# A hybrid decoder layer on eight cores: another order of loads and work at the start, at the change of halves of the output projection, and pool sums on GpSimd

## The chip, the cores and the metric

The kernel runs on the 8 cores of one Trainium2 chip. A core has five engines with instruction streams of their own: TensorE (PE; its weight loads are listed as PEld), VectorE (DVE), ScalarE (ACT), GpSimd (POOL) and SyncE (SP). Transfers are issued from SyncE's and from GpSimd's queue and run on the core's 16 DMA engines; GpSimd's also turn f32 into bf16 on the way, and add to what stands in memory. The metric is device microseconds of the slowest core; every core has the same program and its own 2048 tokens.

## What is computed

Each core takes 2048 tokens x of 2048 channels, half a sequence. The reference, cut:

```python
h = rmsnorm(x, norm_pre)
xa, ga, u, vb, gb, q, gc = split_cols(h @ w_in)            # 7 x 1024 columns
ya = pool_mixer(xa, w_pool, scale) * silu(ga)              # windows 2, 4, 8, 16; 4 groups of 256
yb = spatial_gating(u, vb, ...) * silu(gb)                 # chunks of 128 tokens, 8 heads
yc = memory_cross_attention(q, k_m, v_m) * silu(gc)        # 4 heads, 256 memory tokens
y  = concat([rmsnorm(ya, g_a), rmsnorm(yb, g_b), rmsnorm(yc, g_c)])
x  = x + rmsnorm(y @ w_out, norm_post)
```

The pool mixer takes, for each channel, the mean over the last 2, 4, 8 or 16 tokens less the token itself, and maps each group of 256 channels by a 256x256 matrix.

## The kernel before

A Python planner (`Prog`) writes an instruction list for each engine in the order in which the program text names the operations, and finds the semaphore waits from what each reads and writes. Engines and queues work their lists strictly in order, so the order of the text is the order of the work around the change.

Tokens are handled in four blocks of 512 (`tb`). x stands in memory transposed, as 16 pieces of 1 MB (four a block, `load_x`), each with four of the 16 channel tiles k. Piece rows are 8 KB in a partition, except for block 1, whose pieces go into free parts of the h buffer in runs of 2 KB. `w_d` holds the weights as f32 chunks of 128x2048; `load_group` loads four chunks (0.5 MB each as bf16) into a half of a ring of 8 slots. `proj` multiplies one slot (128 columns) by a block: 16 products of 128x128 by 128x512, one for each k, into one of the 7 free PSUM banks (`bank`, least recently used first; `release` gives held ones back).

The first group, A0, holds the first pool channels (slots 0 and 1) and their gates (2 and 3). Blocks 0 and 1 start raw: `x_raw` multiplies x by the norm's weight and casts it, ScalarE squares x in halves of pieces (`sq0`, `sq1`), TensorE sums the squares by a product with ones (`sm0`, `sm1`), `rstd_bc` makes the reciprocal root, and the evictions from PSUM multiply by it (`xa_evict` with raw, `gate_evict`). Later uses of the block need `x_norm`, which writes h again with the root in it. `norm_halo` and `a_halo` do the same for the 16 tokens ahead of the core's own.

In the old start SyncE issues parameters (`cp`), halo (`xh`), the four pieces of block 0 and two small tables. GpSimd's queue waits for the third piece and then loads A0. Block 1's x waits for A0's third chunk; the pool weights wait for the third piece of block 1 and stand ahead of A1 on GpSimd's queue. Block 0 is multiplied slot by slot, with the evictions and the pool chain of each; block 1 quarter by quarter, four slots side by side. Then `unit(1, 0, ...)` and `stream(1, 1, ...)` (group A1 for blocks 0 and 1), `stream(0, 2, ...)` and so on; the dictionaries say after which step of k other work is put in. `a_chain` makes the sliding sums of one 128-channel tile: for group 1 two adds of 512 columns (line 639), a combination (645) and small edge operations, all on VectorE. `pool_part` multiplies by the pool weights and makes y; `pair_ss` adds two squares on GpSimd (555).

The output projection comes last: 16 token rows of 128, in two halves (7 rows, then 9), each over four column blocks `db` and three branches `br` (in the order 0, 2, 1), eight products each (`o_mm`, `o_evict`). Its weights (1 MB of bf16 for a db and br, two chunks) go through six slots by `o_slot`; `load_wo` issues the next. `by_branch` does a list of rows by columns, a `unit` one row with all three branches. `final` normalizes a row in half 0 (line 1258) and adds it to the output in memory, where `copy_x` has put x before; it issues on GpSimd's queue, as the weights do. Half 1 does the same for its first five rows; for the last four `load_xrow` loads x into a row buffer that is done with, and `quarter` adds it and stores through SyncE. Row buffers 0 to 6 lie over the old h; 7 and 8 lie in parts of y that are used up, in pieces of 256 f32.

## Time and profile before

| | us |
|---|---|
| median of three runs (1257.85 to 1285.99) | 1285.12 |
| the profiled execution | 1259.11 |
| its span, slowest core (core 6; cores 1253.1 to 1257.5) | 1257.5 |
| TensorE busy | 1216.6 (97%) |
| VectorE, ScalarE, GpSimd busy | 533.4, 442.2, 164.1 |

TensorE is the engine that is hardly ever idle. What the profile calls idle before an instruction is the time in which its engine did nothing, with the engine or transfer whose end let it go on. The span is from the first instruction to the last, so what lies outside it is 1.6 us here.

### The profile page before, as it was taken

The page shows a single profiled execution, that of the slowest core. Times are in us where ns is not written, and L with a number is a line of the kernel's source. Part 1 is how long each engine was busy: PE and PEld are TensorE (multiplying, and loading weights), DVE is VectorE, ACT ScalarE, POOL GpSimd, SP SyncE. Part 2 cuts the span into 40 slices and gives each one's busy share as a digit, 9 for nine tenths or more (in the row PEclk, how much of TensorE's full clock was granted, in tenths as well). Part 3 has the DMA queues.
Part 4 walks back from the last instruction along what each step waited for, and adds up shares of the span by engine and source line. Part 5 has one row for each costly group of instructions (what it writes and reads, how often), then busy time and mean ns, then how long its engine had stood idle before and what let it go on. Part 6 is the DMA issues. An engine that isn't in the chain of part 4 may idle for free.

```text
span 1257.5 us, 17343 instructions; the slowest of 8 cores (1253.1 to 1257.5 us)
## 1 busy us (share of the span) xinstructions
PE 1216.6 (97%) x6088; PEld 574.1 (46%) x6210; DVE 533.4 (42%) x896; ACT 442.2 (35%) x811; POOL 164.1 (13%) x208
## 2 busy tenths in 40 slices
PE   4999999999999999999999999999999999999996
PEld 1444455444444444444444444444444444434443
DVE  2686664456444444443222233232233237222366
ACT  3566622223555455553222222222232222222222
POOL 0000221101011111111001010101010112112021
PEclk9999999999999999999999999999999999999999
DMA  8974399320313040304005249947282669994299
GB/s 194 207 226 134 53 163 155 60 41 3 65 43 62 1 68 1 67 2 67 1 1 84 50 67 179 159 65 129 45 158 38 101 101 153 155 161 60 42 176 259
DMA packets 32757, 119.39 MB, mean 95 GB/s; under 512 B 3296, under 2 KB 9696, under 8 KB 29024
## 3 DMA queue, kind: packets, MB, share of 16 engines
q0 software_dynamic: 22480, 76.03, 38.1%
q1 hardware_dynamic: 10192, 42.25, 13.2%
q8 instruction: 51, 0.84, 0.3%
q14 instruction: 34, 0.28, 0.1%
HBM read 164.93 MB, written 29.36 MB: 155 GB/s over the span
## 4 chain that ended last, share of the span: by engine, by line
PE 90%; DMA 5%; DVE 2%; issue 2%; ACT 1%; SPq 0%; DVEq 0%; POOL 0%; ACTq 0%; POOLq 0%
PE ps L382 89%; DMA arena<-wst 4%; DMA arena<-xT 1%; PE ps L965 1%; DVE arena L479 0%; DVE arena L1258 0%; DVE arena L639 0%; DVE arena L1225 0%; DVE arena L645 0%; PE ps L562 0%; SPq L386 0%; DVE arena L1293 0%; DVE arena L660 0%; ACT L593 0%; ACT arena L612 0%
## 5 line engine op out<-in xcount | busy, mean ns | idle before, releaser
L382 PE MATMUL ps<-arena 128*128 128x512 bf16 (+3 forms) x5800 | 1210.9, 367 | 31.3 <-ACT arena L453 14.4
L382 PEld LDWEIGHTS ps<-arena 128*128 128x128 bf16 x5922 | 561.1, 98 | 665.2 <-issue 42.6
L1225 DVE SCALAR_TENSOR_TENSOR arena<-ps,arena 128x512 f32<-128x512 f32 x128 | 95.7, 750 | 165.4 <-PE ps L382 161.7
L537 ACT ACTIVATE arena<-arena 128x512 bf16<-128x512 f32 x96 | 68.8, 716 | 248.0 <-DVE arena L1114 173.7
L1229 ACT ACTIVATE ps<-arena 128x512 f32<-128x512 f32 x64 | 38.5, 601 | 222.9 <-PE ps L382 144.9
L389 POOL DMA_DIRECT2D arena<-wst x120 | 66.8, 571 | 329.2 <-PE ps L382 299.8
L1108 DVE SCALAR_TENSOR_TENSOR arena<-ps,arena 128x512 f32<-128x512 f32 x32 | 24.0, 751 | 155.4 <-PE ps L382 63.8
L555 POOL TENSOR_TENSOR arena<-arena 128x512 bf16<-128x512 bf16 x28 | 34.7, 1240 | 366.4 <-ACT arena L540 273.1
L593 ACT ACTIVATE arena<-ps 128x512 f32<-128x512 f32 x60 | 35.2, 596 | 125.2 <-PE ps L382 125.0
L639 DVE TENSOR_TENSOR arena<-arena 128x514 f32<-128x514 f32 (+5 forms) x72 | 55.2, 766 | 50.2 <-ACT arena L612 45.2
L540 ACT ACTIVATE arena<-arena 128x512 bf16<-128x512 f32 x96 | 58.8, 613 | 0.0
L572 POOL TENSOR_TENSOR arena<-arena 128x512 f32<-128x512 f32 (+2 forms) x28 | 32.3, 1155 | 180.7 <-ACT arena L540 178.7
L1042 DVE BATCH_NORM_STATS2 arena<-ps 128x6 f32<-128x512 f32 x32 | 22.3, 697 | 65.9 <-PE ps L382 63.1
L1222 ACT ACTIVATE arena<-ps,arena 128x512 f32<-128x512 f32 x64 | 43.5, 682 | 15.9 <-PE ps L382 12.2
L479 DVE SCALAR_TENSOR_TENSOR arena<-arena 128x512 bf16<-128x512 f32 x64 | 46.3, 787 | 0.8 <-ACT arena L448 0.8
L911 DVE CAST arena<-ps 128x512 bf16<-128x512 f32 x32 | 22.1, 691 | 47.4 <-PE ps L382 43.2
L453 ACT ACTIVATE arena<-arena 128x1024 bf16<-128x1024 f32 (+1 forms) x37 | 36.7, 1032 | 14.1 <-PE ps L382 11.3
L979 DVE TENSOR_TENSOR arena<-ps,arena 128x512 f32<-128x512 f32 x32 | 20.6, 686 | 45.7 <-PE ps L382 45.7
L612 ACT COPY arena<-ps 128x512 f32<-128x512 f32 x28 | 16.3, 580 | 47.1 <-PE ps L562 35.1
L1238 POOL TENSOR_TENSOR arena<-arena 128x512 f32<-128x512 f32 x15 | 19.2, 1280 | 85.0 <-ACT ps L1229 83.3
L1258 DVE SCALAR_TENSOR_TENSOR arena<-arena 128x2048 f32<-128x2048 f32 x12 | 29.6, 2471 | 1.2
L940 ACT ACTIVATE ps<-ps,arena 128x256 f32<-128x256 f32 x64 | 28.5, 445 | 3.2
(78 smaller groups left out, 425.5 us busy)
## 6 DMA issues: line engine op xcount, KB each, us to landing
arena<-wst POOLq DMA_DIRECT2D x120, 512.0 KB, 13.5
arena<-xT SPq DMA_DIRECT2D x16, 1024.0 KB, 11.3
out<-arena POOLq DMA_DIRECT2D x12, 1024.0 KB, 14.9
arena<-x SPq DMA_DIRECT2D x4, 1024.0 KB, 17.9
out<-arena SPq DMA_DIRECT2D x16, 256.0 KB, 9.1
arena<-memT SPq DMA_DIRECT2D x2, 1024.0 KB, 6.1
arena<-norm_post SPq DMA_DIRECT2D x1, 1024.0 KB, 9.8
arena<-poolw_l POOLq DMA_DIRECT2D x1, 512.0 KB, 7.6
```

The source lines that it names most:

```text
L382: return lambda e: e.matmul(out, lhsT=lhsT, rhs=rhs, start=start, stop=stop)
L389: return P.op("pool", lambda e: e.dma_start(out=out, in_=in_), reads, writes, waits, dma_sem=sem)
L453: P.op("act", lambda e: e.activation(out=sqx[si][:, 0:n].rearrange("p (k t) -> p k t", k=k), in_=src, func=AF.Square), reads=[Ms], writes= ...
L479: P.op(eng, lambda e: e.scalar_tensor_tensor(out=hT[:, k, tb * 512:(tb + 1) * 512], in0=x_v(tb, k // 4)[:, k % 4, :], scalar=cp[:, CP_GPRE ...
L537: P.op("act", lambda e: e.activation(out=yT[:, c, tb * 512:(tb + 1) * 512], in_=tmp[ti][:], func=AF.Copy, scale=cp[:, CP_GBR + c:CP_GBR + ...
L540: P.op("act", lambda e: e.activation(out=sq[si][:], in_=tmp[ti][:], func=AF.Square), reads=[M_tmp[ti]], writes=[M_sq[si]])
L555: P.op("pool", lambda e: e.tensor_tensor(out=sqp[:], in0=sq[0][:], in1=sq[1][:], op=ALU.add), reads=[M_sq[0], M_sq[1]], writes=[M_sqp])
L593: P.op("act", lambda e: e.activation(out=tmp[ti][:], in_=psb(b), func=AF.Silu), reads=[bk(b)], writes=[M_tmp[ti]])
L639: P.op(eng if lvl == 0 else "dve", lambda e, cur=cur, dst=dst, lo=lo, sh=sh: e.tensor_tensor(out=dst[:, lo:528], in0=cur[:, lo:528], in1=c ...
L1222: P.op("act", lambda e: e.activation(out=ra, in_=pv, func=AF.Identity, scale=sc(c)), reads=[bk(b), ("rbr", br)], writes=[row_M(i, db)])
L1225: P.op("dve", lambda e: e.scalar_tensor_tensor(out=ra, in0=pv, scalar=sc(c), in1=ra, op0=ALU.mult, op1=ALU.add), reads=[bk(b), ("rbr", br) ...
L1229: P.op("act", lambda e: e.activation(out=asrow(i, psb(b)), in_=ra, func=AF.Square, accum_out=sc(ST_SO + t * 4 + db)), reads=[row_M(i, db)] ...
```

## The change

Three places are changed.

The start. Weights of A0 are packed by k: chunk pc holds k 4pc to 4pc+3 of all four slots (`ringK`, `w_slot`). The first x piece is issued ahead of parameters and halo. A0 waits for nothing, block 1's x neither; pool weights and A1 wait for block 1's second piece. TensorE does 22 products on zeros. Block 0 goes by quarters, four slots side by side in four held banks. The halo's steps are put between the quarters, its product for A0 and the pool chains behind block 1. Eight casts of block 1 stand ahead of the evictions of block 0. Block 1 begins with its first two quarters for slots 0 and 1, then for 2 and 3; the other two quarters go four slots side by side. Norms of block 0 come a quarter later than before.

Blocks 0 and 1 of group A1. The sliding adds (`a_lv`) go on GpSimd, the rest of the chain (`a_fin`) stays on VectorE, at other places; the Silu of the four raw gates (`gate_act`) comes later, in one run.

The output projection. Slots are taken in another order; in half 0 the third column block is done by columns for branches 0 and 2, and what is left row by row, with the stores of rows 3 to 6 between the weight loads; half 1 begins with three free row buffers (row 9 is new, in pieces of 128 f32), takes rows 0 to 5 after them, and starts with four rows by columns. The rows of tokens copied ahead are split as 5, 4 and 3.

The diff, cut (the host's packing by k, and where `proj` and `a_halo` take their slot from `w_slot`, are left out):

```diff
+    def w_slot(s, k):
+        return ringK[:, k, s, :] if kmaj[0] and s < 4 else ring[:, s, k, :]
...
+    P.op("dve", lambda e: e.memset(sqx[1][:, 0:512], 0.0), writes=[M_sqx[1]])
...
+    x0 = [load_x(0, 0)]
     dma_sp(cp[:], cp_d, writes=["cp"], sem="d_c0")
     dma_sp(xh[:].rearrange("p k t -> p (k t)"), xhT_d, writes=["xh"], sem="d_c1")
-    x0 = [load_x(0, pc) for pc in range(4)]
+    x0 += [load_x(0, pc) for pc in range(1, 4)]
     dma_sp(cinv[:].rearrange("p g t -> p (g t)"), cinv_d, writes=["cinv"], sem="d_c2")
     dma_sp(ident[:], ident_d, writes=["ident"], sem="d_c3")
-    load_group(("A", 0), waits=[x0[2]])
+    for pc in range(4):
+        dma_pool(ringK[:, pc * 4:pc * 4 + 4].rearrange("p k s c -> p (k s c)"), w_d[CH[("A", 0, pc)]],
+                 writes=[M_ring(pc)], sem=f"d_w{pc}")
...
-    def a_chain(g, cc, tb, eng="dve"):
+    def a_lv(g, cc, tb, eng="dve"):
...
+    def a_chain(g, cc, tb):
+        if g:
+            a_lv(g, cc, tb)
+        a_fin(g, cc, tb)
+
+    def a_fin(g, cc, tb):
...
+    def gate_mul(tb, dc, b, ts):
+        P.op("dve", lambda e: e.tensor_tensor(out=tmp[ts + dc][:], in0=psb(b), in1=rst[tb][:], op=ALU.mult),
+             reads=[bk(b), M_rst[tb]], writes=[M_tmp[ts + dc]])
+
+    def gate_act(i):
+        P.op("act", lambda e: e.activation(out=tmp[i][:], in_=tmp[i][:], func=AF.Silu),
+             reads=[M_tmp[i]], writes=[M_tmp[i]])
...
-    norm_halo()
+    x1 = [load_x(1, pc) for pc in range(4)]
+    dma_pool(poolw[:].rearrange("p g c d -> p (g c d)"), poolw_d, writes=[M_T], sem="d_c4", waits=[x1[1]])
+    load_group(("A", 1))
+
+    P.group("pe", [mm(psb(7), ones[:], sqx[1][:, 0:512], True, True) for _ in range(22)],
+            reads=[M_sqx[1], "ones"], writes=[bk(7)])
     sq0, sm0 = block_sums(0)
-    for i in range(8):
-        sq0(i)
-        x_raw(0, 2 * i)
-        x_raw(0, 2 * i + 1)
-        if i:
-            sm0(i - 1)
-    sm0(7)
-    x1 = [load_x(1, pc, waits=[wtok[("A", 0, 2)]] if pc == 0 else ()) for pc in range(4)]
-    dma_pool(poolw[:].rearrange("p g c d -> p (g c d)"), poolw_d, writes=[M_T], sem="d_c4", waits=[x1[2]])
-    load_group(("A", 1))
-
+    sq1, sm1 = block_sums(1)
+    bs0 = [bank(True) for _ in range(4)]
+    for pc in range(4):
+        sq0(2 * pc)
+        for k in range(pc * 4, pc * 4 + 4):
+            x_raw(0, k)
+        sq0(2 * pc + 1)
+        if pc == 0:
+            halo_sq()
+        if pc == 1:
+            halo_norm()
+        for s in range(4):
+            proj(s, 0, bs0[s], range(pc * 4, pc * 4 + 4))
+            if s > 1:
+                sm0(2 * pc + s - 2)
+        if pc == 0:
+            halo_rstd()
+
+    for k in range(8):
+        x_raw(1, k)
     for s in range(4):
-        b = bank()
-        proj(s, 0, b)
-        if s < 2:
-            a_halo(0, s)
-            xa_evict(0, s, 0, b, True)
-            a_chain(0, s, 0)
-        else:
-            if s == 3:
-                for k in range(4):
-                    x_raw(1, k)
-            gate_evict(0, s - 2, b, True, 0)
-
-    sq1, sm1 = block_sums(1)
+        (xa_evict if s < 2 else gate_mul)(*((0, s, 0, bs0[s], True) if s < 2 else (0, s - 2, bs0[s], 0)))
+    release(*bs0)
     bs = [bank(True) for _ in range(4)]
-    for pc in range(4):
-        if pc:
-            for k in range(pc * 4, pc * 4 + 4):
-                x_raw(1, k, "dve" if k % 4 < 2 else "act")
-            sm1(2 * pc - 2)
-            sm1(2 * pc - 1)
+    for p in range(2):
+        sq1(2 * p)
+        sq1(2 * p + 1)
+        for pc in range(2):
+            for s in range(2 * p, 2 * p + 2):
+                proj(s, 1, bs[s], range(pc * 4, pc * 4 + 4))
+            if p == 0 and pc == 1:
+                sm1(0)
+                sm1(1)
+        if p == 0:
+            for k in range(4):
+                x_norm(0, k)
+    sm1(2)
+    sm1(3)
+    for pc in range(2, 4):
+        for k in range(pc * 4, pc * 4 + 4):
+            x_raw(1, k, "dve" if k % 4 < 2 else "act")
         sq1(2 * pc)
         sq1(2 * pc + 1)
-        for k in range(pc * 4, pc * 4 + 4):
+        for k in range(pc * 4 - 4, pc * 4):
             x_norm(0, k)
         for s in range(4):
             proj(s, 1, bs[s], range(pc * 4, pc * 4 + 4))
+            if s > 1:
+                sm1(2 * pc + s - 2)
+    for k in range(12, 16):
+        x_norm(0, k)
     for pc in range(4):
         load_x(2, pc, waits=[wtok[("A", 1, 2)]] if pc == 0 else ())
     for pc in range(2):
         load_x(3, pc)
     P.op("dve", lambda e: e.tensor_scalar(out=poolw[:, 0], in0=poolw[:, 0], scalar1=0.5, scalar2=None,
                                           op0=ALU.mult), reads=[M_T], writes=[M_T])
-    sm1(6)
-    sm1(7)
+    for cc in range(2):
+        a_halo(0, cc)
+        a_chain(0, cc, 0)
...
     unit(1, 0, {0: [C(xa_evict, 0, cc, 1, bs[cc], True) for cc in range(2)] + [gates1],
-                2: N(1, 0, 3), 3: [C(pp, 0, 0)], 4: N(1, 3, 6) + [C(a_chain, 0, cc, 1) for cc in range(2)],
-                6: N(1, 6, 9) + [C(a_chain, 1, 0, 0), C(sq2, 0), C(sq2, 1)],
+                2: [C(a_lv, 1, 0, 0, "pool")] + N(1, 0, 3) + [C(gate_act, i) for i in range(4)], 3: [C(pp, 0, 0)],
+                4: [C(a_fin, 1, 0, 0), C(a_lv, 1, 1, 0, "pool")] + N(1, 3, 6) + [C(a_chain, 0, cc, 1) for cc in range(2)],
+                6: N(1, 6, 9) + [C(sq2, 0), C(sq2, 1)],
                 7: [C(sm2, 0), C(sq2, 2), C(sm2, 1), C(sq2, 3)]}, False)
     stream(1, 1, {0: [C(sm2, 2), C(sq2, 4)], 1: [C(sm2, 3), C(sq2, 5)], 2: [C(sm2, 4), C(sq2, 6)],
-                  4: [C(a_chain, 1, 1, 0), C(sm2, 5), C(sq2, 7)], 6: [C(sm2, 6)], 7: [C(sm2, 7)],
+                  4: [C(a_fin, 1, 1, 0), C(sm2, 5), C(sq2, 7)], 6: [C(sm2, 6)], 7: [C(sm2, 7)],
                   8: [C(pp, 0, 1)]}, 9)
     sq3, sm3 = block_sums(3)
-    stream(0, 2, {0: [C(pp, 1, 0)], 1: [C(a_chain, 1, 0, 1)], 3: [C(a_chain, 1, 1, 1)], 5: [C(sq3, 0)], 6: [C(sq3, 1)],
+    stream(0, 2, {0: [C(a_lv, 1, 0, 1, "pool")], 2: [C(pp, 1, 0), C(a_fin, 1, 0, 1), C(a_lv, 1, 1, 1, "pool")],
+                  5: [C(sq3, 0)], 6: [C(sq3, 1)],
                   7: [C(sm3, 0)],
-                  8: [C(sm3, 1), C(sq3, 2)], 9: [C(sq3, 3)], 10: [C(sm3, 2)], 11: [C(pp, 1, 1)], 12: [C(sm3, 3)]})
+                  8: [C(sm3, 1), C(sq3, 2)], 9: [C(sq3, 3)], 10: [C(sm3, 2), C(a_fin, 1, 1, 1)], 11: [C(pp, 1, 1)],
+                  12: [C(sm3, 3)]})
     for pc in range(2, 4):
         load_x(3, pc)
     load_mem()
...
     stream = [(half, db, br) for half in range(2) for db in range(4) for br in BRO]
-    o_slot = [i % 5 for i in range(12)] + [2, 3, 5, 4, 0, 1, 2, 3, 5, 4, 0, 1]
...
 
-    XC = [(0, 7), (7, 10), (14, 16)]
...
+    T1 = {i: 7 + p for p, i in enumerate(ordr)}
 
     def tok_of(half, i):
         return i if half == 0 else T1[i]
+
+    def row_c(i, n=1):
+        return (0, 256, 384, 4 * n) if i == 9 else ((i - 7) * 8, 0, 256, 2 * n)
 
     def row_ap(i, db):
         if i < 7:
             return rows[i][:, db, :]
-        c0 = (i - 7) * 8 + db * 2
...
+
+    def step(half, db, i, br):
+        o_mm(half, db, i, br)
+        o_evict(half, db, i, br)
...
 
     by_branch(0, 0, list(range(7)), True)
-    for db in range(1, 3):
-        by_branch(0, db, [0, 1], False)
-        for i in range(2, 5):
-            unit(0, db, i)
-        by_branch(0, db, [5, 6], True)
-    by_branch(0, 3, [0, 1], False)
+    by_branch(0, 1, [0, 1], False)
+    for i in range(2, 5):
+        unit(0, 1, i)
+    by_branch(0, 1, [5, 6], True)
+    for br in (0, 2):
+        for i in range(7):
+            step(0, 2, i, br)
+        load_wo(1)
+    late_cols = [(2, 1), (3, 0), (3, 2), (3, 1)]
+    for db, br in late_cols:
+        for i in range(2):
+            step(0, db, i, br)
     final(0, 0)
-    unit(0, 3, 2)
-    final(0, 1)
-    unit(0, 3, 3)
-    load_wo(1)
-    final(0, 2)
-    unit(0, 3, 4)
-    final(0, 3)
-    unit(0, 3, 5)
-    final(0, 4)
-    unit(0, 3, 6)
-    final(0, 5)
+    for i in range(2, 6):
+        step(0, 2, i, 1)
+        step(0, 3, i, 0)
+        if i < 4:
+            final(0, i - 1)
+        step(0, 3, i, 2)
+        if i == 3:
+            load_wo(1)
+        step(0, 3, i, 1)
+    for db, br in late_cols:
+        step(0, db, 6, br)
+        load_wo(1)
+        if db == 2:
+            final(0, 3)
+        elif br != 1:
+            final(0, 4 + br // 2)
     final(0, 6)
-    load_wo(3)
     for db in range(2):
-        by_branch(1, db, ordr[:2], False)
-        for i in ordr[2:7]:
+        m = 4 - 2 * db
+        by_branch(1, db, ordr[:m], False)
+        for i in ordr[m:7]:
             unit(1, db, i)
         by_branch(1, db, ordr[7:], True)
     seq = [(0, 2), (1, 2), (2, 2), (3, 2), (0, 3), (4, 2), (1, 3), (2, 3), (5, 2), (3, 3), (4, 3), (6, 2),
```

## Rows read from the trace of the kernel before

**Rows 1.** Busy time by stretch, core 6; PEclk is the granted clock.
```profile
0.00:25.20 25.20, 8.41 (x32) 1.60 (x33) 8.21 (x22) 11.52 (x14) 2.69 (x8) 1.00 0.85 205
25.20:29.40 4.20, 4.17 (x10) 1.50 (x11) 0.00 (x0) 0.00 (x0) 0.00 (x0) 1.00 1.04 147
...
60.00:110.00 50.00, 45.57 (x240) 20.44 (x244) 39.16 (x63) 32.58 (x44) 4.37 (x3) 1.00 0.64 192
...
200.00:1045.00 845.00, 840.44 (x4256) 402.01 (x4340) 316.63 (x548) 286.27 (x540) 95.77 (x124) 1.00 0.39 66
...
1104.00:1113.80 9.80, 7.55 (x34) 2.92 (x32) 1.83 (x3) 2.10 (x4) 3.71 (x4) 1.00 1.03 160
1113.80:1118.10 4.30, 4.16 (x11) 1.55 (x13) 0.75 (x1) 0.72 (x2) 0.00 (x0) 0.62 1.03 166
```

**Rows 2.** Timeline of all engines, 0 to 48 us: start, duration, what.
```profile
1.96 2.60 SPq L386 DMA_DIRECT2D arena<-xT  x4
...
7.17 0.58 PE L382 MATMUL ps<-arena 128*128 128x16 bf16 x16 [7.17 <-ACT arena L453]
...
9.53 1.68 DVE L475 TENSOR_SCALAR arena<-arena 128x512 bf16<-128x512 f32 x4 [0.51 <-DMA arena<-xT]
...
16.84 2.48 POOL L389 DMA_DIRECT2D arena<-wst  x4 [16.14 <-DMA arena<-xT]
...
25.23 21.12 PE L382 MATMUL ps<-arena 128*128 128x512 bf16 x114 [2.46 <-DMA arena<-wst]
...
47.80 0.54 POOL L389 DMA_DIRECT2D arena<-poolw_l  x1 [28.47 <-DMA arena<-xT]
```

**Rows 3.** DMA queues at 9:16, 20:33, 36:48 us: packets, MB, engines' share.
```profile
q1 hardware_dynamic: 305, 2.21, 98.9%
...
q0 software_dynamic: 530, 1.97, 105.6%
...
q1 hardware_dynamic: 1883, 3.76, 96.8%
```

**Rows 4.** DMA queues at 1229:1233 us, x rows beside stores.
```profile
q0 software_dynamic: 89, 0.71, 88.1%
q1 hardware_dynamic: 93, 0.09, 12.9%
```

**Rows 5.** The page, DMA issues: KB each, us from issue to landing.
```profile
arena<-poolw_l POOLq DMA_DIRECT2D x1, 512.0 KB, 7.6
```

**Rows 6.** Timeline of all engines, 56 to 112 us.
```profile
60.21 1.28 ACT L446 ACT_TABLE_LOAD   x1 [2.73 <-PE ps L382]
...
65.38 1.28 ACT L662 ACT_TABLE_LOAD   x1 [2.47 <-DVE arena L660]
...
68.70 20.02 PE L382 MATMUL ps<-arena 128*128 128x16 bf16 x102 [1.26 <-ACT arena L612]
...
101.59 1.47 POOL L555 TENSOR_TENSOR arena<-arena 128x512 bf16<-128x512 bf16 x1 [7.16 <-PE ps L382]
102.16 1.45 DVE L645 SCALAR_TENSOR_TENSOR arena<-arena 128x512 bf16<-128x512 f32 x1
...
104.69 2.75 PE L382 MATMUL ps<-arena 128*128 128x512 bf16 x12 [0.38 <-DVE arena L479]
...
106.72 0.69 DVE L645 SCALAR_TENSOR_TENSOR arena<-arena 128x512 bf16<-128x512 f32 x1
...
108.49 3.18 PE L382 MATMUL ps<-arena 128*128 128x512 bf16 x14 [1.05 <-DVE arena L479]
```

**Rows 7.** Timeline of TensorE, 1103 to 1130 us.
```profile
1113.89 16.31 PE L382 MATMUL ps<-arena 128*128 128x512 bf16 x65 [2.04 <-DMA arena<-wst]
```

**Rows 8.** Timeline of GpSimd, 1000 to 1257 us.
```profile
1067.06 3.63 POOL L389 DMA_DIRECT2D arena<-wst  x6
```

**Rows 9.** Timeline of VectorE, 1185 to 1258 us.
```profile
1237.39 1.41 DVE L1293 SCALAR_TENSOR_TENSOR arena<-arena 128x512 f32<-128x512 f32 x2 [4.24 <-DMA arena<-x]
```

**Rows 10.** DMA queues at 1209:1211.5 us, a store in 1 KB packets.
```profile
q0 software_dynamic: 456, 0.47, 124.6%
```

More of the change, by code:

```diff
@@ L309, in M_ring, with M_slot @@
         return Mem((RG + s * 4 * KB, 4 * KB))
+    kmaj = [True]
+    def w_slot(s, k):
+        return ringK[:, k, s, :] if kmaj[0] and s < 4 else ring[:, s, k, :]
+    def M_slot(s, ks=range(16)):
+        return Mem(*[(RG + k * KB + s * 256, 256) for k in ks]) if kmaj[0] and s < 4 else M_ring(s)
     M_tmp = [Mem((o_tmp[i], 2 * KB)) for i in range(2)]
@@ L482, in x_norm, with halo_sq, halo_rstd, halo_norm @@
             reads=[x_M(tb, k // 4, k % 4, 1), M_rst[tb], "cp"], writes=[M_hT(tb, [k])])
-    def norm_halo():
+    def halo_sq():
+        P.op("act", lambda e: e.activation(out=sqh[:], in_=xh[:], func=AF.Square), reads=["xh"], writes=[M_tmp[3]])
+    def halo_rstd():
         b = bank()
-        si = sq_op(xh[:], "xh", 256, 16)
-        P.group("pe", [mm(psb(b, 0, 16), ones[:], sqx[si][:, k * 16:(k + 1) * 16], k == 0, k == 15)
-                       for k in range(16)], reads=[M_sqx[si], "ones"], writes=[bk(b)])
+        P.group("pe", [mm(psb(b, 0, 16), ones[:], sqh[:, k, :], k == 0, k == 15) for k in range(16)],
+                reads=[M_tmp[3], "ones"], writes=[bk(b)])
         rstd_bc(b, 16, rsh[:], "rsh")
+    def halo_norm():
         P.op("dve", lambda e: e.tensor_tensor(
@@ L522, in proj @@
     def proj(slot, tb, b, ks=range(16)):
-        P.group("pe", [mm(psb(b), ring[:, slot, k, :], hT[:, k, tb * 512:(tb + 1) * 512], k == 0, k == 15)
-                       for k in ks],
-                reads=[M_ring(slot), M_hT(tb, ks)], writes=[bk(b)])
+        P.group("pe", [mm(psb(b), w, hT[:, k, tb * 512:(tb + 1) * 512], k == 0, k == 15)
+                       for k, w in [(k, w_slot(slot, k)) for k in ks]],
+                reads=[M_slot(slot, ks), M_hT(tb, ks)], writes=[bk(b)])
     late = []
@@ L599, in a_halo @@
         bh = bank()
-        P.group("pe", [mm(psb(bh, 0, 16), ring[:, r0 + cc, k, :], hTh[:, k, :], k == 0, k == 15)
-                       for k in range(16)], reads=[M_ring(r0 + cc), "hTh"], writes=[bk(bh)])
+        P.group("pe", [mm(psb(bh, 0, 16), w, hTh[:, k, :], k == 0, k == 15)
+                       for k, w in [(k, w_slot(r0 + cc, k)) for k in range(16)]],
+                reads=[M_slot(r0 + cc), "hTh"], writes=[bk(bh)])
         P.op("act", lambda e: e.copy(out=xa[g % 2][cc][:, 0:16], in_=psb(bh, 0, 16)),
@@ L612, in xa_evict @@
             P.op("act", lambda e: e.copy(out=X_[:, 16:528], in_=psb(b)), reads=[bk(b)], writes=[MX])
-    def a_chain(g, cc, tb, eng="dve"):
+    def a_lv(g, cc, tb, eng="dve"):
+        X_, w, sh, lvl = xa[g % 2][cc], 2 << g, 1, 0
+        cur, Mc = X_, M_xa[g % 2][cc]
+        while sh < w:
+            lo = 16 - (w - 2 * sh)
+            dst, Ms = s_[lvl % 2], M_s[lvl % 2]
+            P.op(eng, lambda e, cur=cur, dst=dst, lo=lo, sh=sh: e.tensor_tensor(
+                out=dst[:, lo:528], in0=cur[:, lo:528], in1=cur[:, lo - sh:528 - sh], op=ALU.add),
+                reads=[Mc], writes=[Ms])
+            cur, Mc = dst, Ms
+            sh *= 2
+            lvl += 1
+    def a_chain(g, cc, tb):
[3 more added lines that the diff above has]
+    def a_fin(g, cc, tb):
         w = 2 << g
@@ L680, in pool_part, with a_block @@
         pair_ss(0, tb, g == 0, g == 3)
-    bg = []
-    def pump(n=1):
-        for _ in range(n):
-            if bg:
-                bg.pop(0)()
-    def a_block(g, tb, raw=False, n=(0, 0, 0, 0)):
+    def a_block(g, tb):
         r0 = halves[("A", g)] * 4
@@ L791, in unit @@
             else:
-                gate_evict(tb, s - 2, b, False, ts)
+                silu(b, ts + s - 2)
             do(2 * s + 1)
@@ L1120, in build_program @@
     stream = [(half, db, br) for half in range(2) for db in range(4) for br in BRO]
-    o_slot = [i % 5 for i in range(12)] + [2, 3, 5, 4, 0, 1, 2, 3, 5, 4, 0, 1]
+    o_slot = [i % 5 for i in range(12)] + [2, 5, 3, 4, 0, 1] * 2
     onext = [0]
@@ L1187, in row_M @@
             return Mem((o_row[i] + db * 2 * KB, 2 * KB))
-        c0 = (i - 7) * 8 + db * 2
-        return Mem(*[(YA + c * 4 * KB, KB) for c in (c0, c0 + 1)])
+        c, lo, hi, w = row_c(i)
+        return Mem(*[(YA + k * 4 * KB + lo * 4, (hi - lo) * 4) for k in range(c + db * w, c + db * w + w)])
     def row_full(i):
@@ L1398, in _pack_weights @@
     wst = np.empty((NCH, 128, 2048), np.float32)
+    first = [w_in[:, c:c + 128].reshape(4, 4, 128, 128) for c in (C_XA, C_XA + 128, C_GA, C_GA + 128)]
     for g in range(4):
@@ L1407, in _pack_weights @@
             wst[CH[("B", g, 2 * s + 1)]] = _slot(w_in[:, C_U + c:C_U + c + 128])
+    for pc in range(4):
+        wst[CH[("A", 0, pc)]] = np.stack([w[pc].transpose(1, 0, 2) for w in first], axis=2).reshape(128, 2048)
     for hf in range(2):
```

48 lines of the change are left out of this document (16 added, 32 removed).

## The prediction

> **What bounds the kernel now.** I read the busy time by stretch first. From 200 to 1045 us TensorE is busy 840.4 of 845 us, so nothing that the change does to other engines there can show; only places where TensorE waits, or where its clock is low, are worth anything [rows 1]. Those are the start (8.4 us busy of 25.2, then ten products at 0.42 us each, the 1.2 GHz level), the stretch 60 to 110 us (4.4 us idle), and 1104 to 1118 us (2.25 us idle and then products at half rate, granted clock 0.62) [rows 1]. The timeline of the start then shows what TensorE waits for: x piece 0 is used at 9.53 us, but the weights of group A0 are issued only at 16.84, when the third x piece has landed, and the first product runs at 25.23 [rows 2]. The queue shares show that the DMA engines are full almost from there on: x moves 2.21 MB in 7 us, weights 1.97 MB in 13 us (as written), x of block 1 3.76 MB in 12 us, each with some 97% of the engines or more [rows 3]. So one x piece (1.05 MB) costs 3.3 us of all engines and one weight chunk (0.52 MB) 3.45 us. The start is therefore a question of the order in which full DMA engines deliver, and hardly of compute.
>
> The sum goes against the profiled execution, 1259.1 us (span 1257.5). One of the three shown runs lies beside it (1257.85); the other two are 2.2% longer, and the forecast is for executions like the profiled one. About 2% is what a measurement here can tell from no change.
>
> **The front.** Mark: in the old kernel the sums of block 1 end and group A1 begins on TensorE at 60.0 us (ScalarE goes on to the reciprocal root at 60.21) [rows 6]. Where does that mark go?
>
> Removed: the wait of the weights for x piece 2, and the wait of block 1's x for the weights. Now x of both blocks (8 pieces) stands in SyncE's queue from the start, and A0 (4 chunks) in GpSimd's. Up to x1's second piece the engines must carry 4 x pieces (13.3), 4 chunks (13.8), two pieces of x1 (6.7) and small transfers (estimate 1.4): 35.2 us. First bytes at about 2.1, since x is now SyncE's first issue (it was at 1.96 after two others), and about 1 us lost in the slow start (x piece 0 was used at 9.53, which is later than 2 + 1.4 + 3.3 would give) [rows 2]: 38.3, and 0.9 for landing: x1 piece 1 is there at about 39.2. Block 0 needs less than that: its last x quarter lands at about 31, its 80 products take 17 us in all and overlap the loads by quarters, so it ends near 40 even when some run at the low level. The 22 warming products lie in idle time and cost nothing, and their gain is mostly lost again while quarters are awaited.
>
> From 40.9 (x1 quarter 1 cast, 4 x 0.42 [rows 2]) TensorE has 72 products of block 1 left, 15.5 us at 0.216, and two halo groups, 0.9 us (0.58 us each at the low level [rows 2]). Undisturbed, the mark would be at 57.3, 2.7 us early.
>
> But pool weights and all of A1 are issued on GpSimd's queue as soon as x1 piece 1 lands; in the old kernel they waited for piece 2 (issue at 47.80 [rows 2]), and piece 3 was through before them. How do two queues share? At 1229 to 1233 us, where x rows of 1 KB and stores of 8 KB stand in the two queues, 93 packets of one and 89 of the other go: packet for packet, so that the small ones get 13% of the time [rows 4]. Pieces of x1 go in 2 KB packets of 0.10 us (1883 in 12 us over 16 engines [rows 3]), weights in 4 KB packets of 0.43. A pool weight transfer took 7.6 us from issue to landing [rows 5], of which 3.45 are transfer and 0.9 landing, so GpSimd's queue starts 3.2 us after its issue: 42.5. Piece 2 is then through (41.6), piece 3 has sent 9 of its 32 packets on each engine, and the other 23 go one by one against weights: 23 x 0.53 = 12.2 us, landing at 55.6 instead of 45.9. Casting takes 1.3 us, the last quarter's 20 products 6.4 us (TensorE stood idle for some 3 us, so ten at 0.42), the halos 0.9: mark at 64.2, **4.2 us late**. Bounds: -2.7 (no disturbance) and +11.5 (the queue starts at once and catches piece 2 too). I take 4.2, since rows 4 and 5 are the nearest rows for the sharing and for the lag.
>
> The Trainium skill, "DMA: Bandwidth & Descriptors", section "Queues, rings and completion order", has an engine drain a whole packet of some 9 to 17 descriptors from one queue before it turns to the next. By that, piece 3 would need two turns against two chunks and land at about 52.6, and the mark would be 1.2 late. Rows 4 speak for turns of one row, but of other sizes than here.
>
> What moves with it: the four evictions of block 0 stand behind eight casts of x1 on VectorE, which costs nothing, since the sums end later than the casts; the pool chain of group 0 for block 0 stands behind the sixteen norms and ends where it did, relative to the mark. SyncE's next loads (x2) wait for A1 chunk 2, which lands before 60 in both cases, well ahead of their first use some 11 us behind the mark.
>
> **60 to 110 us.** Two stalls should go. The one of 1.26 us at 68.7: ScalarE loads the Silu table at 65.38 as soon as VectorE's product lets it, and so copies the xA block late [rows 6]. In the new order the gate activations stand behind that copy. And 0.38 + 1.05 us, where TensorE waits for norms on VectorE that stand behind pool sums [rows 6]; these norms now come ahead, and four sums of 0.75 us leave VectorE. Against it stand the added waits: the closing pool operations wait on VectorE for GpSimd, with norms queued behind them, and the adds of GpSimd hold VectorE up. An operation of 0.69 us (106.72) took 1.45 us (102.16) while GpSimd added beside it [rows 6], so of 3.0 us saved about 2.6 may be lost. The order alone is enough, I think: **-2.7**, bounds -3.5 and +0.5.
>
> **The change of halves.** TensorE waits 2.25 us and then does ten products at 0.42 instead of 0.216, another 2.0 [rows 1, 7]. The cause: the last six chunks are issued at 1067.06, behind all seven stores of half 0 [rows 8]. Now each late load stands ahead of one of the stores, and the last is issued with one store behind it. A store takes 5.6 us per MB (0.47 MB in 2.5 us [rows 10]), a load of two chunks 6.9. With the half ending at 0, the queue is busy from about -30 with six stores and five loads, 68 us, so the last weights land at +38 and are wanted at +53 (nine rows of 24 products and 32 more). Rows 7 to 9 are free at the start of half 1, and the others are stored before they are wanted. The stall goes whole: **-4.0**, bounds -4.3 and -3. Other work of that stretch is the same columns in another order; its cover is the row of PSUM banks, and no wait of TensorE shows there now.
>
> **The tail.** One row buffer of 8 KB lines becomes one of 512 B lines, for a store and for an x load. Stores in 1 KB packets go at 5.6 us per MB, no slower than large ones; at half that size I bound it between 0 and twice that. VectorE already waits 4.24 us there for x behind stores [rows 9]. I take **+0.8**, bounds 0 and +3. Copies of x to the output are split otherwise, with the same bytes, in stretches where TensorE never waits: nothing.
>
> Sum: 1259.1 + 4.2 - 2.7 - 4.0 + 0.8 = 1257.4, say **1257.5**: no change that can be told.
>
> **The rivals.** (a) The third piece is not held up, or in longer turns only: the mark at 57.3 to 61.2, the time 1250.5 to 1254.5. For it speaks that no row shows 2 KB packets beside weights; against it rows 4. (b) Slower than before: GpSimd's queue starts sooner than 3.2 us, and then piece 2 is caught as well; with a lag of 1 us 44 packets go against all 40 of the weights, x1 is complete at 62, the mark 10.5 late, the time 1263.7. It decides when piece 3 lands after 57.3 us: from there the front loses more than the other terms give. (c) GpSimd's adds cost VectorE more than they take off: an add lasts 1.47 us [rows 6], four in the stream block up to 5.9 us of norms against 3.0 saved, the stalls grow, and the middle term is +1 instead of -2.7: 1261. The skill's page "SBUF — State Buffer", section "Who interferes with whom", says that a VectorE operation with two SBUF inputs and a GpSimd operation that reads SBUF exclude each other wholly. Our pair of rows shows 0.76 us of delay for 1.47 of overlap, so about half. (d) The last weights are still late, because a store's VectorE step holds GpSimd's queue: without the -4.0, 1261.4.
>
> **How the numbers follow.** Forecast 0.42, (a) 0.27, (b) 0.14, (c) 0.11, (d) 0.06. The range 1250 to 1265 takes in the forecast, most of (a) and (b) and the bounds of the other terms. No case reaches 2% (1234 or 1284): faster 0.04, same 0.94, slower 0.02, the small ones for what none of the cases holds.
>
> **What would show it.** A gap on TensorE between 50 and 60 us, ended by a cast whose x piece landed far more than 10 us after the one before, shows the packet sharing right; no gap, and A1 begun before 58, shows (a). No wait for a weight load after 1050 us, and a granted clock of 1.0 there, shows the third step. Waits for the pool sums on VectorE or TensorE in the streams of 70 to 115 us would show (c). What would make the whole wrong is a bound in block 0 that the rows don't show, such as parameters that land late behind x piece 0 and hold every cast.

## The result and the profile after

The changed kernel ran at 1253.06 us (median of 7, all but one of them 1251.93 to 1255.19). The ratio to the kernel before is **0.9949, interval 0.9938 to 0.9960**: 5 to 8 us less, 6.4 of the 1259.1 us on which the sum was made. Executions in which one die shows a lower clock are longer (1501.14 us here; before, whose median is 1283.7, has four of 1283.7 to 1288.65 that are taken for such ones), and the ratio leaves them out. The profiled execution took 1255.19 us, span 1253.6 on core 4, cores 1247.3 to 1253.6.

The time lies in the range given (1250 to 1265), but the change is clear of zero, and the forecast was 1.6 us less, no change that can be told. By stretch, on the slowest core (columns as in [rows 1]):

```profile
60.00:110.00 50.00, 47.35 (x283) 22.39 (x286) 43.28 (x68) 32.45 (x47) 13.69 (x11) 1.00 0.52 179
200.00:1045.00 845.00, 840.45 (x4257) 402.01 (x4341) 317.17 (x548) 286.24 (x540) 95.16 (x122) 1.00 0.41 67
1104.00:1113.80 9.80, 9.75 (x46) 4.45 (x46) 3.01 (x4) 2.35 (x5) 2.23 (x3) 1.00 1.00 152
1113.80:1118.10 4.30, 4.30 (x22) 1.96 (x20) 1.26 (x2) 0.92 (x3) 0.00 (x0) 1.00 1.01 144
```

Against [rows 1]: 60 to 110 us has 1.8 us more of TensorE's work, the change of halves is full at the full clock (22 products where there were 11), and the long middle is the same to 0.01 us. The start, in the timeline:

```profile
12.30 6.55 PE L392 MATMUL ps<-arena 128*128 128x512 bf16 x36 [3.16 <-DMA arena<-wst]
...
39.08 0.57 POOL L399 DMA_DIRECT2D arena<-poolw_l  x1 [35.15 <-DMA arena<-xT]
...
52.32 0.88 DVE L489 TENSOR_SCALAR arena<-arena 128x512 bf16<-128x512 f32 x2 [3.14 <-DMA arena<-xT]
...
53.89 6.27 PE L392 MATMUL ps<-arena 128*128 128x512 bf16 x25 [2.05 <-DVE arena L493]
```

The products of block 0 begin at 12.30 us (25.23 before [rows 2]). The second piece of block 1 is there at 39.08, where the pool weights that wait for it are issued; 39.2 was forecast. The last piece lands just ahead of its cast at 52.32, where 55.6 was forecast, and TensorE stands still for 2 us ahead of the last quarter. The sign that the prediction named is there, but smaller, and on some cores only.

One core's marks don't carry an argument about 3 us: the cores of one execution differ by 4 to 6. So the tables below give the mean of the eight cores, each read from its own trace. The marks: the start of the 16-column products of A1's first slot (3.45 us behind A1's own first product, so 63.4 where [rows 6] has A1 at 60.0); the first product of 128 columns (line 965 or 1005, near 330 us); TensorE's end, that is its last product's start plus 0.2155 us; and the tail, from there to the core's end.

| mean of 8 cores, us | A1 mark | mark to 128-column product | from there to TensorE's end | tail | span |
|---|---|---|---|---|---|
| before | 62.40 | 268.70 | 914.36 | 9.52 | 1254.98 |
| changed | 62.26 | 265.97 | 910.83 | 11.60 | 1250.65 |
| difference | -0.1 | -2.7 | -3.5 | +2.1 | -4.3 |
| forecast | +4.2 | -2.7 | -4.0 | +0.8 | -1.7 |

Two terms came as worked out, to within half a us, the tail is off within its bounds, and the first is wrong by 4 us. The forecast was made for the slowest core, and counted from core 6 of before, whose mark of 63.41 is 1.0 us later than the mean. The experiments ask why the front was wrong, and what stands behind the tail.

### The profile page after: what moved, and what is told of

Read it like the earlier page. It is cut to its first block, busy times and chain, and to the rows that moved or that the text cites. A ratio compares the mean times of both kernels' runs of the same rounds, so it can differ in the third digit from the quotient of the medians.

```text
span 1253.6 us, 17379 instructions; the slowest of 8 cores (1247.3 to 1253.6 us)
## 1 busy us (share of the span) xinstructions
PE 1218.0 (97%) x6110; PEld 577.5 (46%) x6232; DVE 533.9 (43%) x891; ACT 438.4 (35%) x807; POOL 174.0 (14%) x216
## 4 chain that ended last, share of the span: by engine, by line
PE 92%; SPq 2%; DMA 2%; DVE 2%; issue 1%; ACT 1%; DVEq 0%; ACTq 0%
PE ps L392 91%; SPq L396 2%; DMA arena<-xT 2%; DVE arena L493 1%; PE ps L1005 1%; DVE arena L535 0%; DVE arena L702 0%; DVE arena L639 0%; PE ps L580 0%; DVE arena L672 0%; DVE arena L1336 0%; ACT L460 0%; DVEq L1436 0%; ACT arena L460 0%; ACT arena L631 0%
## 5 line engine op out<-in xcount | busy, mean ns | idle before, releaser
L639 DVE TENSOR_TENSOR arena<-arena 128x526 f32<-128x526 f32 (+5 forms) x64 | 49.7, 776 | 50.0 <-ACT arena L631 45.4
L493 DVE SCALAR_TENSOR_TENSOR arena<-arena 128x512 bf16<-128x512 f32 x64 | 51.7, 875 | 0.8 <-ACT arena L462 0.8
L467 ACT ACTIVATE arena<-arena 128x1024 bf16<-128x1024 f32 x36 | 36.4, 1049 | 13.9 <-PE ps L392 13.2
```

The lines of the kernel that those rows point to most:

```text
L467: P.op("act", lambda e: e.activation(out=sqx[si][:, 0:n].rearrange("p (k t) -> p k t", k=k), in_=src, func=AF.Square), reads=[Ms], writes= ...
L493: P.op(eng, lambda e: e.scalar_tensor_tensor(out=hT[:, k, tb * 512:(tb + 1) * 512], in0=x_v(tb, k // 4)[:, k % 4, :], scalar=cp[:, CP_GPRE ...
L639: P.op(eng, lambda e, cur=cur, dst=dst, lo=lo, sh=sh: e.tensor_tensor(out=dst[:, lo:528], in0=cur[:, lo:528], in1=cur[:, lo - sh:528 - sh] ...
```

## The experiments

Each is compared with the kernel before on the same chip. Chips differ a little (before: 1256 to 1259 us), so marks and ratios are set against each other, and not times.

**e1 and e2: each half of the change alone.** e1 is the kernel before with every hunk of the diff from `stream = [(half, db, br) ...` on; e2 is the changed kernel without them.

```diff
 e1, on the kernel before:
-    ordr = [7, 8, 0, 1, 2, 3, 4, 5, 6]
+    ordr = [7, 8, 9, 0, 1, 2, 3, 4, 5]
...
 e2, on the changed kernel:
-    ordr = [7, 8, 9, 0, 1, 2, 3, 4, 5]
+    ordr = [7, 8, 0, 1, 2, 3, 4, 5, 6]
...
```

> The kernel before with the changed output projection alone. Theory (the three places add up, and the longer tail belongs to the row in pieces of 128 f32): TensorE ends 3.5 us earlier than before (mean of the cores), the tail behind it grows from 9.5 to 11.6 us, the time falls by 1.4 us. Rival (the tail grows because a TensorE that is earlier from the front on runs into transfers that are not): the tail stays near 9.5 to 10.5 us and the time falls by 2.5 to 3.5 us.

> The changed start and pool sums, with the output projection of before. Theory: the halo products of group A1 come at 62.3 us (mean of the cores) as in the changed kernel, the stretch behind them gives 2.7 us, the end keeps its stall of 4 us and its tail of 9.5: the time falls by 2.9 us. Rival (the term on record, +4.2 for the start): the time is 1.5 us above before.

Measured: e1 0.9989 (0.9979 to 0.9998), that is -1.4 us; e2 0.9976 (0.9964 to 0.9988), -3.0. Marks:

| | A1 mark | to 128 columns | to TensorE's end | tail |
|---|---|---|---|---|
| e1 | 62.14 | 268.39 | 910.82 | 9.96 |
| e2 | 60.56 | 265.81 | 912.76 | 8.60 |

Both times are the theory's. Their sum is 4.4 us, and the whole change is worth 6.4; the intervals (0.2 to 2.6, 1.5 to 4.5 and 5.0 to 7.8 us) leave room for a plain sum, but don't show it. The marks miss the theory in three places: e1's tail is 9.96 us, the rival's value and not 11.6; e2's mark is 60.56 for 62.3, and its tail 8.60 for 9.5. By the mean spans of the profiles (1251.31 and 1247.73 us, before 1254.98) e1 would gain 3.7 us and e2 7.3, so what one profile says of a time can be off by some us, and the ratio, from ten executions of each, decides.

Two details. What the old change of halves costs (from the 128-column product to TensorE's end, against the 910.82 us of the new order) is 1.9 us in e2 and 3.5 in the kernel before, so it varies; here is its wait on e2's slowest core, in TensorE's timeline:

```profile
1107.22 22.97 PE L392 MATMUL ps<-arena 128*128 128x512 bf16 x98 [2.27 <-DMA arena<-wst]
```

And e2 has the changed kernel's start, with its mark 1.7 us earlier than in the first profile: no core of it stands still ahead of the last quarter. So the stall of core 4 is not a fixed price.

**e3: the row in pieces of 128 f32 taken away.**

```diff
-    ordr = [7, 8, 9, 0, 1, 2, 3, 4, 5]
+    ordr = [7, 8, 0, 1, 2, 3, 4, 5, 6]
```

> The changed kernel with the row order of before in half 1 (7, 8, 0 to 6), so that no row lies in pieces of 128 f32. Theory (512 B rows cost the full DMA engines 2 us): TensorE ends where it did, the tail falls from 11.6 to 9.5 us (mean of the cores), the time is 2 us below the changed kernel, 8 below before. Rival 1 (the tail is longer for another cause): no difference. Rival 2 (the new row buffer is what keeps half 1 from waiting): TensorE waits for row 0 or 1 at 1060 to 1070 us and ends up to 4 us later.

Measured: 1.0018 (1.0007 to 1.0029), slower than before. The tail falls to 9.21, as the theory had it, but from the 128-column product to TensorE's end it takes 916.8 us, 6 more. TensorE's and ScalarE's timelines on the slowest core:

```profile
1107.69 22.59 PE L392 MATMUL ps<-arena 128*128 128x512 bf16 x92 [5.55 <-ACT arena L1266]
...
1106.86 0.69 ACT L1266 ACTIVATE arena<-ps,arena 128x512 f32<-128x512 f32 x1 [13.32 <-DMA out<-arena]
```

That is an eviction into a row buffer whose store isn't through yet; all cores have this wait (2.8 to 5.6 us, ending at 1104 to 1110 us), and behind it the granted clock is 0.59 on this core (1108 to 1113 us). It is rival 2, but with its place wrong: not the first rows of half 1, but the last ones of its first column block, rows 5 and 6, whose stores now stand behind the weights. So the new row buffer is worth more than its dear store costs.

**e4 and e6: pool weights and A1 later.**

```diff
-    dma_pool(poolw[:]..., poolw_d, writes=[M_T], sem="d_c4", waits=[x1[1]])
+    dma_pool(poolw[:]..., poolw_d, writes=[M_T], sem="d_c4", waits=[x1[3]])   (e6: x1[2])
```

> The changed kernel, with pool weights and A1 waiting for the fourth piece of block 1 in place of the second. Theory (only engines that lag hold up the last piece): the stall ahead of the last quarter on cores 4 and 5 (2.2 and 1.3 us) is gone, the mean halo mark is 0.5 us earlier, and A1's chunks come some 5 us later, just in time: time 0 to 1 us below the changed kernel. Rival 1 (packet-for-packet sharing on all engines, as on record): 3 to 4 us earlier. Rival 2 (A1 too late): TensorE waits 1 to 4 us for weights behind 57 us, and the time is up to 4 us longer.

> The changed kernel, with pool weights and A1 waiting for the third piece of block 1. Theory: GpSimd's queue then starts at about 45 us, when all engines but a few are through with the last piece (it was through at 43 to 45.5 in the run that waited for the fourth), so no stall ahead of the last quarter, halo mark at 60.4; and A1, and with it x of block 2, come 3 us sooner than in that run, so that its stalls at 75 us go: 0 to 2 us below the changed kernel. Rival: x of block 2 is late here too, stalls of 0.5 to 1.5 us at 75 us, no gain.

Measured: e4 0.9963 (0.9949 to 0.9977), e6 0.9952 (0.9934 to 0.9969). With nothing beside it the last piece is through at 43.1 to 45.5 us in e4, and no core of either has the stall at 52 us; marks 60.46 and 60.66. But in e4 four cores wait for something else; TensorE on core 5:

```profile
76.72 9.66 PE L392 MATMUL ps<-arena 128*128 128x512 bf16 x44 [1.55 <-ACT arena L467]
```

These are the squares of block 2, whose x waits for A1's third chunk (rival 2's loss, by way of SyncE's queue). In e6 that is gone but for 0.2 us on one core, and still its time is the changed kernel's: TensorE ends 0.4 us earlier than in e5, and the tail is as much longer.

**e5, e7, e8: the changed kernel again, weights sooner, sums on VectorE.**

```diff
 e7:
-    ... poolw_d, writes=[M_T], sem="d_c4", waits=[x1[1]])
+    ... poolw_d, writes=[M_T], sem="d_c4", waits=[x1[0]])
 e8, at all four places:
-    C(a_lv, 1, 0, 0, "pool")
+    C(a_lv, 1, 0, 0, "dve")
```

> The changed kernel once more, beside the next ones. Theory (the last piece of block 1 is held up only on DMA engines that lag, so the stall ahead of the last quarter comes on some cores and in some executions; the end is set by the DMA engines, 63 to 66 us of work from the first store on): halo mark between 60.5 and 62.3 us (mean of the cores), TensorE ends 576 us or so behind 662, that is as far behind the mark as before, the tail lies between 9.5 and 11.6 us; time 5 to 6 us below before. Rival (each of these is fixed): mark 62.3, tail 11.6 as in its first profile.

> The changed kernel, with pool weights and A1 waiting for the first piece of block 1 only. Theory (the rule on record, packet for packet, is right, and only the number of packets left was wrong): GpSimd's queue starts at about 39 us with some 600 packets of 2 KB left, 37 on each engine; at 0.53 us a pair the last piece lands at about 59, TensorE stands still ahead of the last quarter for some 7 to 9 us, and the halo mark comes at 69 to 71. Rival (x1's packets are let through ahead of the weights): the last piece lands before 50, mark below 64.

> The changed kernel with the sliding sums of group 1 on VectorE, at the places where GpSimd does them. Theory (the order alone gives the 2.7 us behind the mark, as on record): from the halo mark to the first product of 128 columns it takes 266 us as in the changed kernel (268.7 before), within 0.7. Rival 1 (GpSimd's part is what counts): 267.5 to 269. Rival 2 (GpSimd's adds hold VectorE up, so that VectorE alone is quicker): 264.5 to 265.3.

| | A1 mark | to 128 columns | to TensorE's end | tail | span |
|---|---|---|---|---|---|
| e5 | 61.00 | 265.95 | 910.82 | 10.88 | 1248.65 |
| e7 | 71.67 | 265.97 | 910.82 | 10.90 | 1259.37 |
| e8 | 60.66 | 266.18 | 910.82 | 12.02 | 1249.69 |

e7 and e8 are one execution each (1262.33 and 1252.56 us).

e5: ratio 0.9949 once more (0.9934 to 0.9965), and the mark 1.3 us earlier than in the first profile of the same kernel. So the mark isn't fixed.

e7 settles the sharing. 37 packets for each engine at 0.53 us were to end at 59; the last of them ended at 57.2 to 59.4 on the eight cores. On the slowest one, queue shares between 42 and 57 us, and then TensorE and ScalarE:

```profile
q0 software_dynamic: 579, 2.12, 87.0%
q1 hardware_dynamic: 365, 0.71, 17.5%
```

```profile
60.42 29.93 PE L392 MATMUL ps<-arena 128*128 128x512 bf16 x179 [8.72 <-DVE arena L493]
```

```profile
58.83 1.33 ACT L487 ACTIVATE arena<-arena 128x512 bf16<-128x512 f32 x2 [9.78 <-DMA arena<-xT]
```

x gets 17.5% of the engines' time, and TensorE stands still for 8.0 to 9.3 us (over the cores). One issue moved by one piece costs 10.7 us of mark. The rule on record was right, then; in the changed kernel there is only little left for it to act on. Queue shares of the changed kernel on core 4, at 8 to 28, 38 to 43.7 and 43.7 to 52 us:

```profile
q0 software_dynamic: 469, 1.72, 54.2%
q1 hardware_dynamic: 476, 2.89, 45.4%
...
q1 hardware_dynamic: 782, 1.54, 89.1%
q0 software_dynamic: 35, 0.14, 13.7%
...
q0 software_dynamic: 366, 1.35, 100.1%
q1 hardware_dynamic: 46, 0.09, 3.7%
```

At 8 to 28 us the two queues go packet for packet, 469 to 476, though most packets of one have 8 KB and those of the other 4 KB. But when the weights are under way (43.7 us), 42 of the 2048 packets of block 1 are left (the other 4 of the 46 are of 4 bytes): 3 for each of the 16 engines, if they were spread evenly, where the prediction had 23. The trace doesn't name a packet's engine, but the end looks like an engine or two that lag: the last 7 gaps between packets are 0.94, 0.40, 0.40, 0.40, 0.53, 0.65 and 0.10 us, most of them about one weight packet apart. The Trainium skill, "DMA: Bandwidth & Descriptors", section "Queues, rings and completion order", has turns of typically 9 to 17 descriptors; these gaps speak for turns of one row, as the sum had it.

e8: from the mark to the 128-column product it takes 266.18 us against 265.95. Who makes the sums is worth 0.2 us, no more than profiles of the new order differ by (265.8 to 266.2); the order gives the rest, as on record.

**e9 and e10: the stores of half 1 sooner.** e9 puts a row's closing steps directly behind its last unit; e10 also takes the first row's last column block one unit sooner.

```diff
 e9:
+        pend = [p] if db == 3 and p < 5 else []
         for q in pend:
             final(1, ordr[q])
...
-        pend = [p] if db == 3 and p < 5 else []
 e10, besides:
-    seq = [(0, 2), (1, 2), (2, 2), (3, 2), (0, 3), (4, 2), ...
+    seq = [(0, 2), (1, 2), (2, 2), (0, 3), (3, 2), (4, 2), ...
```

> The changed kernel; in half 1 a row's closing steps and its store stand directly behind its last unit, and no longer behind the next one, so that the first store starts at about 1179 in place of 1185 us. Theory (from the first store on the DMA engines have 65 us of work without a break, and that sets the end): the tail behind TensorE falls from 10.9 (mean of the cores) towards 8.5, the value of the runs with 60 us of such work; time 2 us below the changed kernel. Rival 1 (the tail is the chain of VectorE and the last stores): tail stays at 10.5 to 11.5, no change. Rival 2 (VectorE's closing step holds up the evictions of the next unit until no PSUM bank is free): TensorE waits behind 1170 us and ends later.

> As e9, and the first row's last column block one unit sooner still (first store at about 1174 us). Theory: the engines' work then ends some 10 us sooner than in the changed kernel, and TensorE's end with the chain behind it sets the end: tail 8 to 8.5 us, time 2 to 2.5 us below the changed kernel, hardly below e9. Rival: the weights of the last column block, whose transfers end at about 1165 us, are wanted too soon; TensorE waits 1 to 5 us at 1165 us, and the time is as much longer than e9's.

Measured: e9 0.9948 (0.9933 to 0.9963), median 1248.8; e10 0.9939 (0.9916 to 0.9961), median 1247.9. Tails 8.13 and 8.32 us against 10.9, mean spans 1245.4 and 1245.5 against 1248.7 (e5). The times say less: by the ratio e9 can't be told from the changed kernel (0.9949), and e10's interval overlaps with it. In the changed kernel the DMA engines are nearly full until the end (DMA share is the last column but one; core 4):

```profile
1230.00:1240.00 10.00, 9.95 (x47) 4.58 (x47) 6.36 (x12) 1.59 (x4) 1.27 (x1) 1.00 0.99 289
1240.00:1253.60 13.60, 1.80 (x9) 0.60 (x7) 7.46 (x14) 2.31 (x6) 1.37 (x1) 0.71 0.87 263
```

and VectorE waits for x there, as in [rows 9]:

```profile
1231.98 1.41 DVE L1336 SCALAR_TENSOR_TENSOR arena<-arena 128x512 f32<-128x512 f32 x2 [4.86 <-DMA arena<-x]
```

The first store of the changed kernel (core 4) and of e10 (slowest core), 12.7 us sooner, and the time that e10's engines have left at the end:

```profile
1185.53 1.49 POOL L1305 DMA_DIRECT2D out<-arena  x1 [32.70 <-DVE arena L1269]
...
1172.79 1.49 POOL L1305 DMA_DIRECT2D out<-arena  x1 [23.15 <-DVE arena L1269]
```

```profile
1230.00:1240.00 10.00, 8.56 (x39) 3.71 (x38) 6.45 (x12) 2.66 (x6) 2.64 (x2) 1.00 0.64 226
1240.00:1246.50 6.50, 0.00 (x0) 0.00 (x0) 3.18 (x6) 0.64 (x3) 0.00 (x0) 0.63 0.43 163
```

So what is gone from the tail was the engines' work. e10 adds nothing to e9's tail; that what is left is the chain behind the last product fits this, but no run takes it apart.

**e11: one warming product in place of 22.**

```diff
-    ... for _ in range(22)]
+    ... for _ in range(1)]
```

> The changed kernel with one warming product in place of 22. Theory (as on record: they lie in idle time, and TensorE falls back to 1.2 GHz anyway while it waits for quarters): the products at 12 us run at 0.42 us in both, the halo mark stays between 60.5 and 61.5 us. Rival (they keep the clock up): the first quarter takes 20 times 0.21 us longer, and the mark comes up to 4 us later.

Measured in one execution: mark 60.84 (e5 61.00). Stretches 12 to 17 and 17 to 25 us, e5 first, then e11, each on its slowest core:

```profile
12.00:17.00 5.00, 4.18 (x20) 1.96 (x21) 0.00 (x0) 0.42 (x1) 0.00 (x0) 1.00 1.03 241
17.00:25.00 8.00, 4.52 (x29) 1.90 (x28) 2.44 (x6) 2.50 (x4) 0.00 (x0) 0.79 1.01 244
```

```profile
12.00:17.00 5.00, 3.95 (x10) 1.50 (x11) 0.00 (x0) 0.42 (x1) 0.00 (x0) 1.00 1.03 239
17.00:25.00 8.00, 7.55 (x46) 3.43 (x44) 2.43 (x6) 2.38 (x4) 0.00 (x0) 1.00 1.01 248
```

With 22, the first quarter runs at 0.21 us a product on this core, the 2.4 GHz level, and then, while quarters are awaited, the granted clock is 0.79 in the next stretch; with one, the first products take 0.40 us each, the 1.2 GHz level (the trace's first entry of the clock on this core is at 18.87 us, so the 1.00 ahead of it says nothing), and the next stretch is full. So the theory's "0.42 us in both" is a miss. Over the eight cores the first 20 products take 0.29 us each with 22 and 0.33 with one, about 1 us in all, and at the mark nothing of it is to be seen.

**e12: e10 and e6 together.**

> e10 with pool weights and A1 waiting for the third piece of block 1, as in e6. Theory (two places that no longer touch each other): no stall ahead of the last quarter of block 1 on any core, halo mark 60.5, tail 8.3, mean span of the cores 1245 to 1245.5; time 7 to 9 us below before (0.993 to 0.9945), 2 to 3 us below the changed kernel. Rival (the slowest core is set by how fast its transfers go, whatever the order): the slowest core stays at 1247.5 or above, within 0.2% of the changed kernel's ratio of 0.9949.

Measured: 0.9932 (0.9905 to 0.9958), median 1248.37; mark 60.54, tail 8.68, no stall ahead of the last quarter on any core, cores 1245.0 to 1246.6 (changed: 1247.3 to 1253.6, and 1246.4 to 1250.3 in e5). By the profiles this and e9, e10 are 3 us below the changed kernel; by the times the intervals still overlap (0.9949, 0.9934 to 0.9965), so that part rests on the profiles.

## Why the prediction was right and wrong

**The front, +4.2: the step that failed.** Arrival of the second piece (39.2 forecast, 39.08), start of GpSimd's queue (42.5; 41.6 for the first packet, 43.7 until it runs on all engines) and the sharing (packet for packet) are right. Wrong is "piece 3 has sent 9 of its 32 packets on each engine, and the other 23 go one by one against weights": 42 of the block's 2048 packets were left, 3 for an engine. The sum took the landing of a piece as the place where all engines stand. The counts of packets say otherwise: on core 4 the two pieces' worth of packets (1024) was through at 36.6 (38.3 in the sum), 2.4 us ahead of the issue at 39.08 that waits for them, and at 42.5 some 150 of 2048 packets were left (9 for an engine, 23 in the sum), which the slow start of GpSimd's queue brought down to 3. (The sum's 0.9 us from a last packet to its landing, for which the prediction names no row, is near: 51.56 to the cast at 52.32 here, 43.1 to the issue at 44.3 in e4.) So only what lags is held up, and with it the piece: the stall comes on some cores and in some executions (0 to 4.6 us in the profiles). Cost of the front: -0.1 in the first profile, and over the seven profiles that keep this start unchanged with 22 warming products (changed, e2, e3, e5, e8, e9, e10; marks 60.5 to 62.3, mean 61.1) about -1.2 us, against 62.3 in the two with the old start (before, e1). With marks that differ by 1.7 us between profiles of one start, that is good to about 1 us. It lies nearest to rival (a), whose 1250.5 to 1254.5 us the time fell into. The sum without disturbance was right: it has A1's first product at 57.3, this mark at 60.75, and e4, e6 and e12, in which nothing holds up the last piece, have it at 60.5 to 60.7. Only the base differs: counted from the mean of the cores and not from core 6, no disturbance is -1.7 and not -2.7. On slowest cores alone (63.41 on core 6, 64.44 on core 4) the front looked like +1.0.

**60 to 110 us, -2.7: right in size** (e2: -2.6 against e1, -2.9 against before), and in part by another way: both stalls named are gone and a third too (1.32 us), and two have come. On core 6 before, 4.4 us of that stretch were idle [rows 1]; on core 4 of the changed kernel it is 2.65. What has come, on core 4:

```profile
103.43 4.91 PE L392 MATMUL ps<-arena 128*128 128x512 bf16 x22 [0.49 <-ACT arena L467]
...
109.94 15.27 PE L392 MATMUL ps<-arena 128*128 128x512 bf16 x68 [1.52 <-DVE arena L672]
```

The second waits for a combination on VectorE that stands behind eight norms, and of these those beside GpSimd's work are slow:

```profile
101.33 7.86 DVE L493 SCALAR_TENSOR_TENSOR arena<-arena 128x512 bf16<-128x512 f32 x8
...
103.72 2.93 POOL L639 TENSOR_TENSOR arena<-arena 128x514 f32<-128x514 f32 x2
...
109.12 0.68 DVE L672 SCALAR_TENSOR_TENSOR arena<-arena 128x512 bf16<-128x512 f32 x1
```

GpSimd's sums are done at 106.65, 2.5 us before the combination starts, so it isn't their end that is waited for. Of the eight norms five take 0.75 us or less and three 1.5 to 1.6; these 2.4 us are more than TensorE's wait of 1.52. So rival (c)'s mechanism exists, and the same shows earlier:

```profile
68.23 2.07 DVE L493 SCALAR_TENSOR_TENSOR arena<-arena 128x512 bf16<-128x512 f32 x3
...
72.96 3.76 DVE L493 SCALAR_TENSOR_TENSOR arena<-arena 128x512 bf16<-128x512 f32 x3
```

Three norms take 2.07 us, and 3.76 beside GpSimd's adds. On balance it costs nothing: with VectorE alone (e8) four stalls of 0.3 to 0.7 us take the place of these. The Trainium skill, "SBUF — State Buffer", section "Who interferes with whom", has an exclusive lock between the two. Here a norm beside GpSimd's adds takes about twice its time, and the kernel's time shows nothing of it; that the two hold each other up agrees, whether wholly these rows don't show. The prediction's "about half" was read wrongly: its two rows overlap from 102.16 to 103.06, 0.90 us and not 1.47 [rows 6], so the delay of 0.76 is most of the overlap.

**Change of halves, -4.0: right in kind, 3.5 in size** against the first profile; the old stall varies (1.9 in e2), and with the new order the eight cores' mean to TensorE's end is 910.82 or 910.83 us in all eleven runs that have it (e3 has another). Rival (d) is out: no wait for a weight load behind 1050 us.

**Tail, +0.8: too small, within its bounds.** With the row in 512 B pieces and the changed order of stores the tail is 9.5 to 12.0 us (eight profiles, mean 10.8), without that row 8.6 to 9.5 (three, mean 9.1): +1.7. Its store takes the engines 8.5 to 10.1 us, a row in 8 KB 5.4 to 6.3: the bound "0 to twice" held. By the packets the row costs the engines some 3 us more, of which 1.7 show in the tail. The sum's "no slower than large ones" for 1 KB packets was a misreading: 2.5 us for 0.47 MB at a share of 124.6% [rows 10] is 6.6 us of all engines for a MB and not 5.6, and in the tails of the profiles a row in 1 KB packets takes 6.8 to 8.2. What the prediction didn't see is that the engines are nearly full up to the end, so that the dear row is paid there. How early TensorE is doesn't matter for it: e7's TensorE ends 10.7 us later than e5's, and the tails are 10.90 and 10.88, since the stores move along.

**Net:** -1.2 -2.7 -3.5 +1.7 = -5.7 us, by the profiles' means; the ratio says -6.4 (5.0 to 7.8). Rival (b) was right as a mechanism (e7) and didn't happen: it takes the issue one piece sooner.
